# A decoder step: GpSimd begins a gather of expert rows only when at most three others are under way

**Profiler page.** How to read it: one execution, slowest core, us unless ns; L and a number is a source line. 1 busy time by engine, 2 the same in 40 slices (tenths; PEclk the granted TensorE clock), 3 DMA queues, 4 the chain that set the end, 5 groups by cost and what they waited for, 6 DMA issues and landing times. The chain is left out here.

```text
span 2489.8 us, 32030 instructions
## 1 busy us (share of the span) xinstructions
PE 2010.4 (81%) x10334; PEld 842.4 (34%) x10334; DVE 1661.3 (67%) x3942; ACT 300.3 (12%) x655; POOL 1277.1 (51%) x1559
## 2 busy tenths in 40 slices
PE   5999999888889987888887678896766776776666
PEld 4444444533456666523332123331111111111111
DVE  3798898864544458667666777566778776767642
ACT  2113222321112111111000101010000000000000
POOL 0333332233333314666666666666666666666664
PEclk8999999999999998999999899898999989899898
DMA  8776775697586739999999999999999999999997
GB/s 307 261 251 221 224 253 201 205 349 234 178 265 221 233 99 348 374 391 404 403 389 370 371 381 391 391 394 373 399 346 338 368 357 374 353 380 371 362 363 269
DMA packets 264363, 794.63 MB, mean 319 GB/s; under 512 B 33296, under 2 KB 64756, under 8 KB 263576
## 3 DMA queue, kind: packets, MB, share of 16 engines
q0 software_dynamic: 191008, 680.63, 73.7%
q1 hardware_dynamic: 73216, 112.20, 12.9%
HBM read 781.60 MB, written 11.11 MB: 318 GB/s over the span
## 5 line engine op out<-in xcount | busy, mean ns | idle before, releaser
L1632 PE MATMUL banks<-arena 128*32 128x512 f32 x2048 | 902.9, 650 | 315.2 <-DMA arena<-in_peer_v,arena 219.3
L2864 DVE CUSTOM_DVE_ANT_0 arena<-arena,banks 128x1024 f32<-128x1024 f32 x496 | 600.8, 1214 | 250.9 <-DMA arena<-in_peer_u,arena 168.9
L986 POOL DMA_INDIRECT arena<-in_peer_v,arena x520 | 497.2, 956 | 317.0 <-remote 155.1
L986 POOL DMA_INDIRECT arena<-in_peer_u,arena x520 | 503.0, 967 | 283.3 <-issue 153.3
L1632 PEld LDWEIGHTS banks<-arena 128*32 128x32 f32 x2048 | 176.9, 115 | 951.8 <-issue 509.4
L1011 PE MATMUL banks<-arena 128*128 128x128 f32 (+6 forms) x1512 | 380.0, 406 | 16.7 <-issue 8.2
L1700 ACT ACTIVATE arena<-banks 128x512 f32<-128x512 f32 (+12 forms) x360 | 154.3, 429 | 1285.8 <-remote 480.0
L968 POOL DMA_DIRECT2D arena<-in_cache_k x256 | 137.4, 537 | 326.3 <-issue 212.1
L1011 PEld LDWEIGHTS banks<-arena 128*128 128x128 f32 (+2 forms) x1512 | 236.8, 191 | 161.1 <-issue 147.1
L968 POOL DMA_DIRECT2D arena<-in_cache_v x256 | 137.3, 536 | 261.0 <-issue 151.6
L2131 DVE TENSOR_TENSOR arena<-arena 128x512 f32<-128x512 f32 x256 | 175.4, 685 | 36.0 <-DMA arena<-scratch_queries 18.0
(11 more groups left out here) (301 smaller groups left out, 1641.0 us busy)
## 6 DMA issues: line engine op xcount, KB each, us to landing
arena<-in_cache_k POOLq DMA_DIRECT2D x256, 256.0 KB, 3.8
arena<-in_cache_v POOLq DMA_DIRECT2D x256, 256.0 KB, 4.2
arena<-in_w_ada SPq DMA_DIRECT2D x12, 2048.0 KB, 12.5
arena<-in_w_in SPq DMA_DIRECT2D x10, 2048.0 KB, 11.3
arena<-in_peer_wq SPq DMA_DIRECT2D x16, 1024.0 KB
arena<-in_peer_u,arena POOLq DMA_INDIRECT x520
arena<-in_peer_v,arena POOLq DMA_INDIRECT x520
scratch_gates<-arena SPq DMA_DIRECT2D x16, 256.0 KB, 3.2
```

The lines of the kernel that those rows point to most:

```text
L986: nc.gpsimd.indirect_dma_start(gathered[:, j, :], None, tables[kind[0]][:, :], OFF(ap=index, axis=0)).then_inc(row_in[j], 16)
L1632: ins = mm(acc[u][32 * j:32 * (j + 1), :], spread[:, n % 2, b, :], gathered_row(("v", t, x))[:, 512 * u:512 * (u + 1)], start=x < 4, stop= ...
L2864: release(nc.vector.tensor_tensor_reduce(out=row, in0=row, in1=h2[:, t, :] if x < WIDE_AT else h2_wide, scale=1.0, scalar=0.0, op0=MUL, op ...
```

**Timings so far.**

- median of 3 runs (lowest, highest): 2494.19 us (2486.55, 2499.33)
- profiled execution: its own time, its span: 2491.49 us, 2489.8 us
- busy: PE, DVE, POOL, ACT: 81%, 67%, 51%, 12%
- DMA: mean rate over the span: 319 GB/s
- DMA queue of the gathers and cache pages (q0): 680.63 MB, 73.7% of the 16 engines' span
- DMA queue of the other loads and stores (q1): 112.20 MB, 12.9%
- DMA queues of kind "instruction" (q8, q14): 82 and 57 packets
- first and last gather issued: 924.9 us, 2467.8 us

**Task.**

```python
t1, i1 = lax.top_k(s1, 16)            # scores against 128 keys, twice, 8 heads a token
t2, i2 = lax.top_k(s2, 16)
...
idx = jnp.take_along_axis(cand_i, pos, axis=-1)     # 16 experts of 16384 a head
gate = jax.nn.softmax(top_s, axis=-1)
u_e = u_tab[idx]                      # rows of 1024
v_e = v_tab[idx]
act = jax.nn.gelu(jnp.einsum('td,thkd->thk', h, u_e))
return jnp.einsum('thk,thkd->td', gate * act, v_e)
```

**Modification.** Ahead of the wait for a free slot, POOL waits until the gather four places earlier in the order has landed.

```diff
+IN_FLIGHT = 4
...
                 at = (t * SLOTS + x) % (SLOTS * (2 if kind == "v" else NT))
                 index = idx_s[:, x:x + 1] if t == NT else (idx_u if kind == "u" else idx_t)[:, at:at + 1]
+                if i >= IN_FLIGHT:
+                    wait_row(pool, GATHERS[i - IN_FLIGHT])
                 if turn:
                     pool.wait_ge(row_free[j], turn)
                 nc.gpsimd.indirect_dma_start(gathered[:, j, :], None, tables[kind[0]][:, :],
                                              OFF(ap=index, axis=0)).then_inc(row_in[j], 16)
```

**After the run.** Change in run time: +6.2%.

The kernel became slower: 2647.50 us (median of 8 runs, 2641.13 to 2652.25) against 2493.24 us (8 runs, 2486.26 to 2499.33), a ratio of 1.0622 with a 95% interval of 1.0603 to 1.0641. That is 154 us more.

The account below looks back on a forecast made before the run. It took POOL (1.24 of 1.44 us a gather) and the DMA engines (share 0.96) as both close to the limit. Wait 50 us, stops 30 to 60, less 40 for slots: about 50 us slower, 2545 us, range 2465 to 2660.

Parts of the forecast that it names:

- four gathers a loop are just enough: POOL's gather loop: (4.5 + 0.4) / 4 = 1.2 us a gather under a limit of four, against POOL's own 1.24 us.
- The added instruction: On POOL, ahead of each gather: another wait, estimated at 0.05 us for each of 1,036 gathers, 50 us slower.
- The stops: POOL's 58 stops on an unknown queue: fewer gathers left to bridge them, 0.5 to 1 us each, 30 to 60 us slower.
- The prediction's way to a faster kernel: Fewer gathers queued: unknown-queue stops (160.8 us) shorten by a third, extra wait hides, 2450 us; chance of faster 0.23.
- Slots: POOL's 67 us of waits for slots that VectorE frees: a slower POOL no longer meets part, giving back 40 us.
- The DMA engines near their limit: Late stretch, 139 gathers in 200 us: DMA engines at a share of 0.96, read as close to the limit.

**Why the prediction was wrong.**

The direction was right and the size a third of what came: 50 us were forecast (2545 us, up to 2660), and 154 us were measured, 2647.5 us. The direction was in good part luck: it came from two costs, of which one was put too high and the other had the wrong sign, while the loss came from a term that was put at nothing.

**The step that failed: four gathers a loop are just enough.** I took 4.5 us from the start of an issue to landing with three other gathers under way, added 0.4 us for the restart, and got 1.2 us a gather, below POOL's 1.24 us; so the limit itself was put at no cost. The 4.5 us came from a single row, a gather begun at 2144.35 us after POOL had stopped for 3.05 us. Three gathers before it had indeed not been taken by their readers yet, but the trace shows that only 110 of all the 4 KB packets issued so far were still to be moved, less than the 128 of one gather. The rows of the kernel before that follow it in the same timeline show what it was worth:

```profile
2145.59 0.93 POOL L986 DMA_INDIRECT arena<-in_peer_u,arena  x1 [0.30 <-issue]
...
2148.07 0.93 POOL L986 DMA_INDIRECT arena<-in_peer_u,arena  x1 [0.31 <-issue]
...
2150.77 1.22 DVE L2864 CUSTOM_DVE_ANT_0 arena<-arena,banks 128x1024 f32<-128x1024 f32 x1 [1.65 <-DMA arena<-in_peer_u,arena]
...
2154.56 1.22 DVE L2864 CUSTOM_DVE_ANT_0 arena<-arena,banks 128x1024 f32<-128x1024 f32 x1 [2.27 <-DMA arena<-in_peer_u,arena]
```

The gather begun at 2145.59 is taken at 2150.77, after 5.2 us, and the one at 2148.07 at 2154.56, after 6.5 us: as soon as more gathers were under way again, landing was back at its usual time (median 6.40 us after 1800 us, 44 rows). With the change in place, and at most four under way, the median is 6.02 us after 1800 us (162 rows). With the restart that is some 6.3 us for four, 1.57 us a gather, and the trace shows 1.58 us there. The 4.5 us were close to what a lone gather needs: with only one allowed under way it was taken after 4.27 us, and the kernel took 5746 us.

**The main cause, then:** with at most four under way, POOL waits for landings, 520.0 us in 750 waits, some 295 us beyond the usual gap of 0.30 us, while about 142 us of older waits are gone. The net is 152 us more idle time on POOL, as much as the kernel lost. That it is the limit, and not the added instruction, the number alone shows: with the same wait in the same place but a limit of six the kernel took 2511.0 us, with twelve, where it never holds POOL back, 2510.6 us, and with three 2960 us. So 136 of the 154 us are the limit.

The Trainium skill, page "DMA: Bandwidth & Descriptors", section "Anatomy of one DMA — SWDGE (gpsimd) path", gives one DMA issued by GpSimd about 2.0 us, setup and completion together, plus its bytes at 436 GB/s, which for 524,288 bytes makes an estimate of 3.2 us. The trace of one gather at a time has 3.3 us from the end of POOL's row (4.26 us less 0.94 us), which is close, but 4.26 us from its start, with the setup that the page counts in. The sum there has no term for the gathers ahead, and with four under way this case's trace has 6.0 - 0.94 = 5.1 us.

**The added instruction** was put at 50 us and cost 18.6 us, the longer program included: with a limit that never binds the kernel took 2510.55 us against 2491.99. The 0.05 us a wait came from no row (0.018 us measured), nor did the 0.4 us to notice a landing: in the late stretch POOL began its next gather 0.24 us after VectorE had taken the row.

**The stops** (58 times POOL stood idle before a gather, 160.8 us in all, until something that the profile doesn't name) were to cost 30 to 60 us more, because fewer gathers would be left to bridge them. The sign was wrong: with the limit of four none is listed, and two late gathers that each had a stop of 4.63 us begin after 0.31 and 0.30 us. The prediction's way to a faster kernel asked for stops shorter by a third and got more than that, and the kernel still became slower, since the waits for landings cost more than the stops had: at least 295 us against 143 us beyond the usual gaps.

**Slots:** 40 us of waits for VectorE's slots were to be given back; those waits fell from 67.3 to 18.2 us, 49 us, so this term was right in size.

**The DMA engines near their limit** was read from a share of 0.96 at 362 GB/s, and that share doesn't show it. After the change the share is 0.95 in the same window and the rate 336 GB/s, so the share hardly told that 7% of the rate had gone. And in the ten us from 2132, as POOL came to the stop that ended at 2144 us, the kernel before had moved 413 GB/s (the last number, behind the share of 1.03), so an average of 362 is not the most that these engines move:

```profile
2132.00:2142.00 10.00, 7.56 (x14) 1.56 (x15) 6.46 (x16) 0.21 (x1) 7.16 (x8) 0.83 1.03 413
```

**What to carry to other kernels.**

A limit on transfers under way is a loop: its pace is the time from the start of an issue to landing, with that many under way, plus the restart, divided by the limit; it is free only where that lies below the pace of the issuing engine with something to spare. Take the landing time from the median of many rows in the steady stretch, pairing issues with their readers in order; a row right after a stall shows an emptier queue and flatters the limit. Before a limit is set, one can read how many transfers the free kernel has under way (here four to five behind the one that lands) and stay above it: a limit of six cost nothing here beyond its instruction; five was not tried.

**What the runs showed of the hardware that was not expected.**

The busy share of the DMA engines is no measure of the rate that is left. At one gather under way the share was 0.40 for 120 GB/s, at three 0.84 for 281, at four 0.94 for 335, without a limit 0.96 for 365: 300 GB/s for a full share at the low end, 380 at the high end. Over the 701st to the 1000th gather the mean time of a 4 KB packet was 219 ns with one gather under way, 194 with three, 182 with four and 171 without a limit, the median 159 ns in each. So some packets' recorded time seems to cover waiting that more transfers under way can fill; what the waiting is was not tested.

The row of a gather on POOL, 0.94 us, ends long before its data is there: a lone gather was taken 3.3 us later. The Trainium skill, page "Perfetto Trace Analysis", section "DMA Instruction — SWDGE (GPSIMD)", says that the end shown for such an instruction is the end of writing descriptors and not of moving data; the trace agrees with these 3.3 us.
